# Half-array fp32 matmuls in two per-block stages: alternating column halves, or one half after the other

## The chip, the cores and the metric

The kernel runs on one core of a Trainium2 chip, as one launch. The metric is the device time of that core in microseconds (us). Three executions of the kernel before took 1834.51, 1838.33 and 1846.01 us; their median is 1838.33 us. The profiled execution is the one of 1846.01 us.

## The reference

One layer of a hybrid recurrent decoder is computed for a prompt of 1024 tokens and for 8 samples of one token, with shared weights. After an adaptive norm one dense projection feeds three groups of heads (HGRN2, Mamba-2 SSD, RWKV-7); their outputs are concatenated and projected, and a SwiGLU feed-forward layer follows. All of it is fp32. The change lies in two of the three head groups, in their output products:

```
# HGRN2, in chunks: o = (intra-chunk attention) v + (q exp(b)) S_enter
o_intra = jnp.einsum('bchts,bcshv->bcthv', att, v)
o_inter = jnp.einsum('bcthk,bchkv->bcthv', q * jnp.exp(b), s_enter)
o = o_intra + o_inter

# Mamba-2 SSD, in chunks of 128: y = (C B^T * decay) x dt + C h_enter exp(acum)
y_intra = jnp.einsum('bctsg,bctsgr,bcsgrp->bctgrp', cb, lmat, xdt)
y_inter = jnp.einsum('bctgn,bcgrpn,bctgr->bctgrp', Cm, h_enter, jnp.exp(acum))
y = y_intra + y_inter
```

HGRN2 has 4 heads of 64 x 64 here, Mamba-2 has 8 heads of 64 in 2 groups.

## The kernel before, in words

Each engine (TensorE `pe`, VectorE `dve`, ScalarE `act`, GpSimd `pool`, SyncE `sp`) has its own instruction list, written from shared plans; semaphores join them. TensorE runs its list in order.

The work has two plans. `PLAN1` holds the input projections and the RWKV-7 blocks, and `PLAN2` (lines 824 to 942) holds the Mamba-2 and HGRN2 blocks, the feed-forward layer and the output. The 1024 prompt tokens are cut into `NB` = 8 blocks of `BLK` = 128. For each block `PLAN2` lists the same items in order: `hg_att`, `hg_state`, `mb_decay`, `hg_o`, `hg_logits`, `mb_prod`, `hg_sq` and so on. Between them stand pieces of dense matmuls: in blocks 0 to 2 the modulation products (`ada`, line 1352), from block 3 on halves of the output projection and of the feed-forward layer (`FILL`, lines 1321 to 1323). After block 7 the list is nearly all dense.

Two of the items matter here, both on TensorE. `HP` = rows 0 to 63 and rows 64 to 127; a matmul whose output is `[HP[hp], ...]` uses one half of the array's columns, and one whose operands are `[HP[...], ...]` uses one half of its rows.

- Stage `o` of `hg` (lines 1674 to 1687): four matmuls of values by attention weights (`HVT`, `HAD`, line 1679: 128 rows, 64 columns of the array, 128 streamed columns), then sixteen of the state by the queries (`HSH`, `HQ`, line 1684: 64 rows, 64 columns, 32 streamed). All go into bank 1.
- Stage `prod` of `mb` (lines 1724 to 1740): for each of the eight heads, one matmul of `XD` and `MM` (line 1732: 128 rows, 64 columns, 128 streamed) and one of the state `STt` and `CE` (line 1735: 64 rows, 64 columns, 128 streamed), which adds into the same output. Heads with even number write rows 0 to 63 of their bank, those with odd number rows 64 to 127. Then two matmuls for the next state (line 1738, 256 streamed).

An fp32 matmul of these is one instruction in the list and two records in the trace (with one weight load each), so line 1732 has 8 x 8 = 64 instructions and 128 records.

On VectorE stage `prod` waits for the whole of these products, then forms `YS` (line 2983), the new state (3029, 3031) and `YS` times its gate (3034); after it stand the copy `HO` (2944) and the square `HT` (2946) of the HGRN2 output, for which TensorE's `hg_sq` (line 1690) waits. `MM` (line 3022), one of the inputs of `prod`, is the last link of the decay chain, which starts with line 1720 on TensorE ahead of stage `o`. Within the RWKV-7 stage `seq` (lines 1541 to 1552) stand pairs of matmuls of the same two kinds, at 64 streamed columns: line 1548 (64 rows, 64 columns) and line 1549 (128 rows, 64 columns) take turns, with one output per pair.

Of the kernel before, what the change touches and what calls it, by code (L numbers as in the profile page):

```python
# [39 lines left out]
P = 128  # L40
# [83 lines left out]
def step(steps, name, b=0):  # L124

    return b * len(steps) + steps.index(name) + 1
# [44 lines left out]
def kernel_program(nc, ins, outs):  # L171
# [83 lines left out]
    with ctx:  # L255
# [190 lines left out]
        XD = r2b.t("XD", [P, 8, 64])  # L446
# [4 lines left out]
        MM = r2b.t("MM", [P, 8, P])  # L451
        E2 = r2b.t("E2", [P, 4, P])
        CE = r2b.t("CE", [P, 4, P])
        STt = r2b.t("STt", [P, 4, 64])
# [294 lines left out]
        for i, u in enumerate(SPLIT):  # L749
# [3 lines left out]
            j = i - 1  # L753
# [499 lines left out]
        def _(pe):  # L1253
            mm = nc.tensor.matmul

            def turn(out, in_, n):
                return nc.tensor.transpose(out, in_, ident[0:n, 0:n])  # L1257
# [92 lines left out]
            def ada_mm(bank, a_, k, w, half=0):  # L1350

                return mm(bank[32 * a_:32 * a_ + 32, :], CT[:, k, :], w, start=(k == 0 and half == 0), stop=(k == KT - 1),
                          skip_group_check=True)
# [33 lines left out]
            for k in range(KT):  # L1387
                last = turn(BK8[7][:, k * 9:k * 9 + 9], C9[:, 0, k * P:(k + 1) * P], 9)
# [3 lines left out]
            for i in range(9):  # L1392
# [6 lines left out]
                if i in ADA_AT:  # L1399
                    k = ADA_AT.index(i)  # L1400
                    pe.wait_ge(ada_loaded[k], 16)
                    for a_ in range(4):
                        last = ada_mm(BK8[1], a_, k, ADAW[k][:, a_ * 512:(a_ + 1) * 512])
# [31 lines left out]
            HP = [slice(0, 64), slice(64, P)]  # L1435
# [195 lines left out]
            M0, M1, M2 = BK8[4:7]  # L1631

            def hg(stage, b):
                def V(name):
                    return hg_dve, step(HG_DVE, name, b)

                def A(name):
                    return hg_act, step(HG_ACT, name, b)

                HB = HB2[b % 2]  # L1640
                if stage == 'att':
                    pe.wait_ge(hgf_dve, step(HGF_DVE, 'factors', b))
                    if b:
                        pe.wait_ge(mb_act, step(MB_ACT, 'rs', b - 1))
                    if 0 < b <= 3:
                        pe.wait_ge(x_act, 9 + b)
                        pe.wait_ge(x_dve, 9 + b)
                    for j in range(2):
                        turn(H0[:, j * P:(j + 1) * P], HB[:, 4 + j, :], P)
                    for j in range(2):  # L1650
                        last = turn(H0[:, (2 + j) * P:(3 + j) * P], HD[:, 5, j, :], P)
                    last.then_inc(hg_pe, 1)

                    for hp, bank in ((0, H1), (1, H0)):
                        if hp:
                            pe.wait_ge(*A('turned'))
                        for j in range(2):
                            for lv in range(6):
                                for s in range(4):
                                    t = slice(32 * s, 32 * s + 32)  # L1660
                                    kk = HD[HP[hp], lv, j, t] if lv < 5 else HK[HP[hp], j, t]
                                    qq = HD[HP[hp], lv, j, t] if lv < 5 else HB[HP[hp], j, t]
                                    last = mm(bank[t, (lv * 2 + j) * 32:(lv * 2 + j) * 32 + 32], kk, qq, start=True,  # L1663
                                              stop=True)
                    last.then_inc(hg_pe, 1)
                elif stage == 'state':
                    pe.wait_ge(*A('v'))
                    pe.wait_ge(*V('masked'))
                    for j in range(2):
                        for hp in range(2):  # L1670
                            last = mm(H0[HP[hp], j * 256:j * 256 + 256], HKT[:, j, 64 * hp:64 * hp + 64],
                                      HVD[:, j, :, 64 * hp:64 * hp + 64], start=True, stop=True)
                    last.then_inc(hg_pe, 1)
                elif stage == 'o':
                    pe.wait_ge(*V('att'))
                    pe.wait_ge(*V('S'))
                    for j in range(2):
                        for hp in range(2):
                            mm(H1[HP[hp], j * P:(j + 1) * P], HVT[:, j, 64 * hp:64 * hp + 64], HAD[:, 2 * hp + j, :],
                               start=(j == 0), stop=False, skip_group_check=True)  # L1680
                    for j in range(2):
                        for s in range(4):
                            for hp in range(2):
                                last = mm(H1[HP[hp], j * P + 32 * s:j * P + 32 * s + 32], HSH[HP[hp], s, j, :],
                                          HQ[HP[hp], j, 32 * s:32 * s + 32], start=False, stop=True,
                                          skip_group_check=True)
                    last.then_inc(hg_pe, 1)
                elif stage == 'sq':
                    pe.wait_ge(*V('squared'))
                    mm(H1[:, 0:2 * BLK], headsum[:, :], HT[:, :, :].rearrange("p j t -> p (j t)"), start=True,  # L1690
                       stop=True).then_inc(hg_pe, 1)
                elif stage == 'x':
                    pe.wait_ge(*V('out'))
                    pe.wait_ge(mb_act, step(MB_ACT, 'rs', b))
                    turn_x(9 + b, XTOK2)

            def mb(stage, b):
                def V(name):
                    return mb_dve, step(MB_DVE, name, b)

                def A(name):
                    return mb_act, step(MB_ACT, name, b)

                if stage == 'turn':
                    if b:
                        pe.wait_ge(mb_dve, step(MB_DVE, 'S', b - 1))
                    else:
                        pe.wait_ge(xb_act, 6)
                        pe.wait_ge(pre_dve, PRE_DVE.index('es') + 1)
                        pe.wait_ge(pre_act, PRE_ACT.index('ed') + 1)  # L1710
                    t_ = slice(b * BLK, (b + 1) * BLK)
                    for t in range(4):
                        turn(M0[:, t * P:(t + 1) * P], XB[t][:, t_], P)
                    turn(M1[:, 0:P], XB[4][:, t_], P)
                    mm(M1[:, P:2 * P], XB[4][0:64, t_], XB[5][0:64, t_], start=True, stop=True)
                    mm(M2[:, 0:P], XB[4][64:P, t_], XB[5][64:P, t_], start=True, stop=True).then_inc(mbf_pe, 1)
                elif stage == 'decay':
                    pe.wait_ge(mbf_dve, step(MBF_DVE, 'cb', b))
                    for h in range(8):
                        last = mm((M2, M0)[h // 4][:, (h % 4) * P:(h % 4 + 1) * P],  # L1720
                                  DTA[:, b, h:h + 1].broadcast_to([P, P]), triu[:, :], start=True, stop=True)
                    last.then_inc(mb_pe, 1)
                elif stage == 'prod':
                    pe.wait_ge(*V('m'))
                    pe.wait_ge(mb_pool, step(MB_POOL, 'ce', b))
                    if b == 0:
                        pe.wait_ge(pre_pool, 1)
                    for j in range(4):
                        gr = j // 2
                        outs = [(M1, M2)[gr][HP[hp], (j % 2) * P:(j % 2 + 1) * P] for hp in range(2)]  # L1730
                        for hp in range(2):
                            mm(outs[hp], XD[:, 2 * j + hp, :], MM[:, 2 * j + hp, :], start=True, stop=False)
                        for hp in range(2):
                            h = (2 * j + hp) % 4
                            last = mm(outs[hp], STt[HP[gr], h, :], CE[HP[gr], h, :], start=False, stop=True)
                    last.then_inc(mb_pe, 1)
                    for gr in range(2):
                        last = mm(M0[HP[gr], 0:256], BT[:, 64 * gr:64 * gr + 64],
                                  XDE[:, 4 * gr:4 * gr + 4, :].rearrange("p h x -> p (h x)"), start=True, stop=True)
                    last.then_inc(mb_pe, 1)  # L1740
                elif stage == 'sq':
                    mb_norm_sum(A, mb_pe)
# [1470 lines left out]
```

## Time and profile before

| | |
|---|---|
| median of 3 executions | 1838.33 us (1834.51 to 1846.01) |
| profiled execution, own time | 1846.01 us |
| its span, first to last instruction | 1844.2 us |
| mean granted TensorE clock over the span | 0.923 |
| busy: TensorE, VectorE, ScalarE, GpSimd | 88%, 57%, 36%, 14% |
| chain that ended last: TensorE, VectorE, ScalarE | 69%, 17%, 8% |

The span and the time of the profiled execution differ by 1.8 us, which lies outside the instructions. A row of the views below names a line of the kernel, an engine, an operation, the output and inputs, the part of the array (rows*columns), the streamed operand, and how many records are merged in it. The granted clock is 1.00 at 2.4 GHz and 0.50 at 1.2 GHz.

### The profile page before, as it was taken

Reading aid. Unit: us, or ns where it says so; the run is one execution under the profiler, and the core shown is the slowest. Engines: PE = TensorE matmul, PEld = TensorE weight load, DVE = VectorE, ACT = ScalarE, POOL = GpSimd, SP = SyncE. Lnnn points to the kernel's source line nnn. Section 1 sums busy time; section 2 is a strip of 40 time slices with the busy share of each in tenths; the row PEclk is TensorE's granted clock in tenths of the full one; section 3 lists DMA queues with packets and bytes.
Section 4 is the critical chain, followed back from the end, with each engine's and each line's share of the span. In section 5 each row is a group of like instructions: output and inputs, shape, how many; then the busy total and the mean of one; then the engine's idle time right before and its main releaser. Section 6 shows DMA issues by size and latency. Waiting matters only on the chain.

```text
span 1844.2 us, 32572 instructions
## 1 busy us (share of the span) xinstructions
PE 1623.2 (88%) x13599; PEld 1477.5 (80%) x13599; DVE 1046.7 (57%) x2159; ACT 660.3 (36%) x1131; POOL 251.9 (14%) x331
## 2 busy tenths in 40 slices
PE   4799999879999766786988799999899999999995
PEld 2798888768888633475877799999899999999995
DVE  5513455676545365677667344576665556655554
ACT  2313333133233322333433244334444444433332
POOL 4411111111110120232333310100000000000000
PEclk9899999888899866787988899999999999999998
DMA  8111001110111244511222344444464535564451
GB/s 311 52 46 35 24 24 31 36 39 32 43 47 36 95 135 155 163 59 54 61 64 64 107 149 126 133 131 128 130 181 151 158 116 149 147 177 135 144 145 64
DMA packets 276426, 188.07 MB, mean 102 GB/s; under 512 B 7823, under 2 KB 264320, under 8 KB 275256
## 3 DMA queue, kind: packets, MB, share of 16 engines
q1 hardware_dynamic: 265602, 159.48, 29.0%
q0 software_dynamic: 7728, 23.27, 3.8%
q10 hardware_dynamic: 2950, 3.24, 0.5%
q8 instruction: 108, 1.77, 0.4%
q14 instruction: 38, 0.31, 0.1%
HBM read 172.82 MB, written 13.18 MB: 101 GB/s over the span
## 4 chain that ended last, share of the span: by engine, by line
PE 69%; DVE 17%; ACT 8%; issue 4%; DMA 2%; SPq 0%; POOL 0%; DVEq 0%; ACTq 0%; POOLq 0%
PE bank L1321 17%; PE bank L1322 17%; PE bank L1323 17%; PE bank L1257 3%; ACT WHI L1899 2%; DVE WLO L2373 1%; PE bank L1549 1%; PE bank L1548 1%; PE bank L1494 1%; PE bank L1487 1%; PE bank L1496 1%; PE bank L1343 1%; PE bank L1663 1%; PE bank L1431 1%; DMA ADAW<-in_w_ada 1%
## 5 line engine op out<-in xcount | busy, mean ns | idle before, releaser
L2373 DVE TENSOR_TENSOR WLO<-RAW,WHI 128x1024 fp32r<-128x1024 f32 (+4 forms) x235 | 247.1, 1052 | 268.2 <-ACT WHI L1899 266.5
L1899 ACT CAST WHI<-RAW 128x1024 fp32r<-128x1024 f32 (+4 forms) x294 | 266.3, 910 | 228.3 <-PE bank L1323 202.2
L1321 PE MATMUL bank<-HAH,WHI 128*128 128x384 f32 (+1 forms) x832 | 277.8, 334 | 10.1 <-DVE HAL L2554 4.6
L1322 PE MATMUL bank<-HAL,WHI 128*128 128x384 f32 (+1 forms) x832 | 274.0, 329 | 0.0
L1323 PE MATMUL bank<-HAH,WLO 128*128 128x384 f32 (+1 forms) x832 | 273.7, 329 | 0.0
L1321 PE MATMUL bank<-HHI,WHI 128*128 128x344 f32 x568 | 192.1, 338 | 10.7 <-DVE HLO L2590 6.6
L1073 POOL TENSOR_TENSOR WLO<-RAW,WHI 128x1024 fp32r<-128x1024 f32 (+1 forms) x59 | 125.0, 2121 | 455.3 <-ACT WHI L1899 455.3
L1322 PE MATMUL bank<-HLO,WHI 128*128 128x344 f32 x568 | 185.5, 327 | 0.0
L1321 PE MATMUL bank<-MIXR,WHI 128*128 128x384 f32 (+2 forms) x528 | 174.0, 330 | 12.9 <-DVE MIXR L2503 3.8
L1323 PE MATMUL bank<-HHI,WLO 128*128 128x344 f32 x568 | 185.2, 326 | 0.0
L1321 PEld LDWEIGHTS bank<-HAH,WHI 128*128 128x128 f32 x832 | 160.5, 193 | 14.2 <-issue 13.4
L1323 PE MATMUL bank<-MIXR,WLO 128*128 128x384 f32 (+2 forms) x528 | 171.5, 325 | 0.0
L1322 PE MATMUL bank<-MIXR,WHI 128*128 128x384 f32 (+2 forms) x528 | 171.3, 325 | 0.0
L1322 PEld LDWEIGHTS bank<-HAL,WHI 128*128 128x128 f32 x832 | 160.4, 193 | 0.1
L1323 PEld LDWEIGHTS bank<-HAH,WLO 128*128 128x128 f32 x832 | 160.0, 192 | 0.0
L1321 PE MATMUL bank<-HBH,WHI 128*128 128x320 f32 x416 | 131.5, 316 | 13.0 <-DVE WLO L2373 12.3
L1322 PE MATMUL bank<-HBL,WHI 128*128 128x320 f32 x416 | 129.1, 310 | 0.0
L1323 PE MATMUL bank<-HBH,WLO 128*128 128x320 f32 x416 | 129.1, 310 | 0.0
L1321 PEld LDWEIGHTS bank<-HHI,WHI 128*128 128x128 f32 x568 | 110.5, 195 | 15.0 <-issue 6.0
L1321 PEld LDWEIGHTS bank<-MIXR,WHI 128*128 128x128 f32 x528 | 101.6, 192 | 17.2 <-issue 15.2
L1322 PEld LDWEIGHTS bank<-HLO,WHI 128*128 128x128 f32 x568 | 110.4, 194 | 0.2
L1323 PEld LDWEIGHTS bank<-HHI,WLO 128*128 128x128 f32 x568 | 110.3, 194 | 0.0
(569 smaller groups left out, 2842.8 us busy)
## 6 DMA issues: line engine op xcount, KB each, us to landing
RAW<-in_w_gate SPq DMA_DIRECT2D x66, 512.0 KB, 4.0
RAW<-in_w_up SPq DMA_DIRECT2D x66, 512.0 KB, 4.0
RAW<-in_w_ada SPq DMA_DIRECT2D x32, 512.0 KB, 4.2
RAW<-in_w_in SPq DMA_DIRECT2D x26, 512.0 KB, 3.9
RAW<-in_w_out SPq DMA_DIRECT2D x24, 512.0 KB, 3.6
RAW<-in_w_down SPq DMA_DIRECT2D x32, 384.0 KB, 3.2
RAW<-in_w_down SPq DMA_DIRECT2D x32, 320.0 KB, 2.9
ADAW<-in_w_ada SPq DMA_DIRECT2D x8, 1024.0 KB, 20.3
```

What stands on the lines that cost most here:

```text
L1073: g.tensor_tensor(wlo[:, 0:nk, :], RAW[u % NRAW][:, 0:nk, :], whi[:, 0:nk, :].bitcast(F32), ALU.subtract).then_inc(w_lo, 1)
L1257: return nc.tensor.transpose(out, in_, ident[0:n, 0:n])
L1321: mm(bank[:, 0:w], whi[:, k, :], hi_k, start=(k == 0), stop=False)
L1322: mm(bank[:, 0:w], whi[:, k, :], lo_k, start=False, stop=False)
L1323: last = mm(bank[:, 0:w], wlo[:, k, :], hi_k, start=False, stop=(k == nk - 1))
L1343: mm(bank[:, 0:CH], whi[:, k, :], HHI[:, k, cols], start=(k == 0), stop=False)
L1431: mm(BK8[2 + v // 2][:, o:o + w], WL[:, j * P:(j + 1) * P], la[:, v, 0:w], start=True, stop=True)
L1487: last = mm(B0[HP[hp], jc * 64:jc * 64 + 64], AM[HP[hp], hp, jc, 64 * hp:64 * hp + 64], X[HP[hp], jc, :], start=True, stop=True)
L1494: mm(B1[HP[hp], jc * 64:jc * 64 + 64], Y[HP[hp], jc, :], PS[HP[hp], jc, :], start=True, stop=True)
L1496: last = mm(B3[HP[hp], jc * 64:jc * 64 + 64], PS[HP[hp], jc, :], Y[HP[hp], jc, :], start=True, stop=True)
L1899: a.copy(w_split(i)[0][:, 0:nk, :], RAW[u % NRAW][:, 0:nk, :]).then_inc(w_hi, 1)
L2373: v.tensor_tensor(wlo[:, 0:nk, :], RAW[u % NRAW][:, 0:nk, :], whi[:, 0:nk, :].bitcast(F32), ALU.subtract).then_inc(w_lo, 1)
```

## The change

The loops of the two stages are nested the other way. In stage `o` the half `hp` becomes the outermost loop, so that all matmuls of one half of the columns stand before those of the other. In stage `prod` each head's two matmuls follow each other directly, instead of the two `XD` matmuls of a pair of heads and then their two `STt` matmuls. The number of matmuls, their shapes, operands, banks and the waits around the stages stay as they are.

```
                 elif stage == 'o':
                     pe.wait_ge(*V('att'))
                     pe.wait_ge(*V('S'))
-                    for j in range(2):
-                        for hp in range(2):
+                    for hp in range(2):
+                        for j in range(2):
                             mm(H1[HP[hp], j * P:(j + 1) * P], HVT[:, j, 64 * hp:64 * hp + 64], HAD[:, 2 * hp + j, :],
                                start=(j == 0), stop=False, skip_group_check=True)
-                    for j in range(2):
-                        for s in range(4):
-                            for hp in range(2):
+                    for hp in range(2):
+                        for j in range(2):
+                            for s in range(4):
                                 last = mm(H1[HP[hp], j * P + 32 * s:j * P + 32 * s + 32], HSH[HP[hp], s, j, :],
                                           HQ[HP[hp], j, 32 * s:32 * s + 32], start=False, stop=True,
                                           skip_group_check=True)
...
-                    for j in range(4):
-                        gr = j // 2
-                        outs = [(M1, M2)[gr][HP[hp], (j % 2) * P:(j % 2 + 1) * P] for hp in range(2)]
-                        for hp in range(2):
-                            mm(outs[hp], XD[:, 2 * j + hp, :], MM[:, 2 * j + hp, :], start=True, stop=False)
-                        for hp in range(2):
-                            h = (2 * j + hp) % 4
-                            last = mm(outs[hp], STt[HP[gr], h, :], CE[HP[gr], h, :], start=False, stop=True)
+                    for h in range(8):
+                        j, hp, gr = h // 2, h % 2, h // 4
+                        out = (M1, M2)[gr][HP[hp], (j % 2) * P:(j % 2 + 1) * P]
+                        mm(out, XD[:, h, :], MM[:, h, :], start=True, stop=False)
+                        last = mm(out, STt[HP[gr], h % 4, :], CE[HP[gr], h % 4, :], start=False, stop=True)
```

TensorE's list before, in block 0, from the end of stage `o` into stage `prod`. `HQ`, `HSH` are stage `o`, `RAW` and `CT` a dense piece, and x2 means two instructions in a row that read alike:

```order
L1684 MATMUL bank1<-HQ_162,HSH_170 64x32 x16
L1352 MATMUL bank3<-RAW2_64,CT_57 32x256 x4
L1732 MATMUL bank5<-MM_212,XD_207 64x128 x2
L1735 MATMUL bank5<-CE_214,STt_215 64x128 x2
L1732 MATMUL bank5<-MM_212,XD_207 64x128 x2
L1735 MATMUL bank5<-CE_214,STt_215 64x128 x2
L1732 MATMUL bank6<-MM_212,XD_207 64x128 x2
```

The same place with the change, where lines 1732 and 1735 have become 1731 and 1732:

```order
L1684 MATMUL bank1<-HQ_162,HSH_170 64x32 x16
L1352 MATMUL bank3<-RAW2_64,CT_57 32x256 x4
L1731 MATMUL bank5<-MM_212,XD_207 64x128
L1732 MATMUL bank5<-CE_214,STt_215 64x128
L1731 MATMUL bank5<-MM_212,XD_207 64x128
L1732 MATMUL bank5<-CE_214,STt_215 64x128
L1731 MATMUL bank5<-MM_212,XD_207 64x128
L1732 MATMUL bank5<-CE_214,STt_215 64x128
L1731 MATMUL bank5<-MM_212,XD_207 64x128
L1732 MATMUL bank5<-CE_214,STt_215 64x128
L1731 MATMUL bank6<-MM_212,XD_207 64x128
```

Before, the list changes between the two kinds after every second matmul, eight groups in a block; with the change it does so after every one, sixteen groups. The sixteen matmuls of stage `o` read alike in the list in both kernels; only which half each of them addresses has moved: 0, 1, 0, 1 and so on before, eight times 0 and then eight times 1 with the change. No other engine's list is moved.

## Rows read from the trace of the kernel before

**Rows 1.** The eight blocks: PE, PEld, DVE, ACT, POOL busy; PEclk, DMA share, GB/s.

```profile
660.00:1035.00 375.00, 294.25 (x3267) 229.70 (x3268) 246.67 (x648) 129.17 (x225) 102.84 (x67) 0.81 0.32 98
```

**Rows 2.** Sums over `prod`, lines 1732 and 1735, blocks 0, 4, 5, 7: PE busy, PEclk; sum of all.

```profile
672.30:677.29 4.99, 4.99 (x33) 0.50 0.05 19
...
852.04:857.03 4.99, 4.99 (x34) 0.50 0.06 17
907.56:910.50 2.94, 2.94 (x34) 1.00 0.30 91
...
1010.20:1013.14 2.94, 2.94 (x34) 1.00 0.30 89
sum 30.69, PE 30.69; mean PE 3.84
```

**Rows 3.** TensorE in order of time, block 7, end of `prod`: start, us.

```profile
1012.77 0.44 PE L1735 MATMUL bank<-CE,STt 64*64 64x128 f32 x4
1013.14 0.65 PE L1738 MATMUL bank<-XDE,BT 128*64 128x256 f32 x4
1013.72 0.45 PE L1321 MATMUL bank<-HAH,WHI 128*128 128x384 f32 x1
```

**Rows 4.** The same of block 0, start and end of `prod`; idle before in brackets.

```profile
672.30 0.69 PE L1732 MATMUL bank<-MM,XD 128*64 128x128 f32 x4 [3.12 <-DVE MM L3022]
...
672.93 0.69 PE L1735 MATMUL bank<-CE,STt 64*64 64x128 f32 x4
...
677.29 1.12 PE L1738 MATMUL bank<-XDE,BT 128*64 128x256 f32 x4
...
678.34 1.08 PE L1352 MATMUL bank<-RAW,CT 128*32 128x256 f32 x8
```

**Rows 5.** TensorE in order of time in two RWKV-7 stages, lines 1548, 1549.

```profile
477.86 0.33 PE L1548 MATMUL bank<-AR,ST 64*64 64x64 f32 x2
478.12 0.33 PE L1549 MATMUL bank<-AM,UV 128*64 128x64 f32 x2
...
479.92 0.65 PE L1343 MATMUL bank<-HHI,WHI 128*128 128x344 f32 x1
...
411.26 0.47 PE L1549 MATMUL bank<-AM,UV 128*64 128x64 f32 x2
411.67 0.47 PE L1548 MATMUL bank<-PR,ST 64*64 64x64 f32 x2
```

**Rows 6.** TensorE in order of time, block 7, stage `o`.

```profile
1004.19 0.66 PE L1679 MATMUL bank<-HAD,HVT 128*64 128x128 f32 x8
1004.78 1.12 PE L1684 MATMUL bank<-HQ,HSH 64*64 64x32 f32 x32
1005.83 0.45 PE L1321 MATMUL bank<-HAH,WHI 128*128 128x384 f32 x1
```

**Rows 7.** The same, line 1464, eight matmuls with the half in the outer loop.

```profile
603.08 1.71 PE L1464 MATMUL bank<-PR,BK 64*128 64x128 f32 x16
```

**Rows 8.** VectorE at `YS`: who it waited for in all; then three blocks in time.

```profile
  PE bank L1735: 25.8, 5
...
857.64 1.11 DVE L2983 SCALAR_TENSOR_TENSOR YS<-XB,PAR,bank 128x128 f32<-128x128 f32 x4
...
861.94 4.32 DVE L2491 SCALAR_TENSOR_TENSOR HAL<-MIX,MOD,HAH 128x384 fp32r<-128x384 f32 x8 [1.80 <-ACT HAH L1984]
...
912.08 1.11 DVE L2983 SCALAR_TENSOR_TENSOR YS<-XB,PAR,bank 128x128 f32<-128x128 f32 x4
...
1014.38 1.11 DVE L2983 SCALAR_TENSOR_TENSOR YS<-XB,PAR,bank 128x128 f32<-128x128 f32 x4
```

**Rows 9.** Sums over a run of lines 1548 and 1549, and what follows it: PEclk.

```profile
477.86:479.92 2.06, 2.06 (x21) 1.52 (x17) 0.58 (x2) 0.00 (x0) 0.00 (x0) 1.00 0.03 8
480.00:490.10 10.10, 10.10 (x52) 8.12 (x52) 1.59 (x5) 0.00 (x0) 0.00 (x0) 0.50 0.00 0
226.73:228.59 1.86, 1.86 (x19) 1.39 (x16) 0.58 (x2) 0.00 (x0) 0.00 (x0) 1.00 0.05 13
```

## The prediction

> **What bounds the kernel now.** I start with the shares on the page (table above): TensorE is busy 88% of the span, VectorE 57%, and TensorE's lines make up 69% of the chain that ended last. So TensorE's list, which runs in order, is the first thing to look at. The sums over the stretch of the eight blocks [rows 1] show what is different there: in 375.0 us TensorE is busy 294.3 us and its granted clock is 0.81, against 0.923 over the whole span. Here TensorE waits for others and they wait for it, block by block. The third view is the time of the changed stage itself, taken from its first matmul to the first of line 1738 [rows 2]. Each row has the stage wholly busy, and its length depends on the clock alone: 4.99 us at 0.50 (blocks 0, 1 and 4), 2.94 us at 1.00 (blocks 3, 5, 6 and 7). The sum of all eight is 30.69 us, which leaves 3.96 us for block 2, where the clock falls inside the stage. The fourth view is VectorE at `YS`, the first instruction that needs the stage's result: it stood idle for TensorE in five blocks, 25.8 us in all [rows 8]. Those are blocks 0, 1, 2, 3 and 6; in 4, 5 and 7 it had other work. So in most blocks any lengthening of the stage goes straight into the chain TensorE, VectorE, TensorE.
>
> **Stage `prod`: the price of one group.** Before, the stage is eight groups of two matmuls (four records each); with the change it is sixteen groups of one. The total of matmuls is the same, so the question is whether a group of one is cheaper than a group of two.
> A group of two with 128 streamed columns takes 2.94 / 8 = 0.367 us at full clock and 4.99 / 8 = 0.624 us at half clock [rows 2]; in order of time it is 1012.77 to 1013.14 [rows 3] and 672.30 to 672.93 [rows 4].
> A group of one is not in this stage, but the RWKV-7 stage has just this pattern, lines 1548 and 1549 in turn: eight groups from 477.86 to 479.92, 0.257 us each at full clock, and 411.26 to 411.67 = 0.41 us at half clock [rows 5]. They stream only 64 columns. To compare, I take the columns off the group of two. The two matmuls of line 1738 stream 256 columns and take 1013.14 to 1013.72 = 0.58 us [rows 3], 0.21 more than those with 128; so 64 columns are worth 0.105 us and a group of two with 64 columns would take 0.367 - 0.105 = 0.26 us. The group of one took 0.257. At half clock line 1738 takes 677.29 to 678.34 = 1.05 us [rows 4], 0.43 more than 0.624, so a group of two with 64 columns would take 0.624 - 0.21 = 0.41 us, and the group of one took 0.41.
> Both say the same: the second matmul of a group, which uses the other half of the columns, costs nothing, and a group costs its full price with one matmul in it. Sixteen groups then take twice as long as eight.
> The bounds: at best a group of one costs half a group of two (nothing lost, +0 us); at worst it costs the same. Rows 5 stand at the second end, and I take it.
> By block: 0 and 1, +5.0 each (half clock); 2, whose 3.96 us are 1.5 us at full clock (4 groups) and 2.5 us at half (4 groups), gets 4 groups at full and 12 at half, 1.5 + 7.5 = 9.0, so +5.0; 4, +5.0; 3, 5, 6, 7, +2.9 each. Together 20.0 + 11.6 = 31.6 us.
>
> **Stage `o`: one switch of halves.** The first four matmuls take 1004.19 to 1004.78 = 0.59 us, the other sixteen 1004.78 to 1005.83 = 1.05 us, in which the two halves each do eight steps side by side, 0.13 us per step [rows 6]. With the change the eight steps of one half stand before the eight of the other. Run strictly one after the other they would add 1.05 us. But line 1464 has its halves (of the rows there) in the outer loop already: its 16 records, at 0.105 us of streaming each, would need 1.7 us for the streams alone, with the start of the first and the way of the last through the array on top; it took 1.71 in all [rows 7]. So something at the seam lies side by side, and I take it as one to two steps. That leaves 6 of 8 steps, +0.8 us. For the first four matmuls, with two per half, the seam covers nearly all, and I take 0. The bounds for the whole stage are 0 (all still side by side) and +1.6 us (none, both parts doubled).
> The Trainium skill, "TensorE: Matmul & The Clock Gate", Part 3, "The mechanism", has matmuls start and end in program order without exception. By that rule the other half could not begin before the last matmul of the first half has begun, and the stage would gain 1.1 us rather than 0.8, an estimate from that page and the steps above; over the blocks where it counts this would be 1.5 us more. Rows 7 are shorter than such an order gives, so the trace leans the other way.
> In blocks 0 to 2 this costs nothing: TensorE waits 3.12 us at the head of `prod` for `MM` of VectorE [rows 4], which comes from line 1720, ahead of stage `o`. That cover goes from 3.1 to 2.3 us. From block 3 on there is no such wait, dense work stands between, and the 0.8 us count: 5 x 0.8 = 4.0 us.
>
> **What of it is absorbed.** In block 4 `YS` starts at 857.64, 0.6 us after the stage ended [rows 2, 8], and behind it VectorE waits 1.80 us more for ScalarE's `HAH` [rows 8], which does not depend on the stage. So of the 5.0 us about 0.5 + 1.8 = 2.3 are taken up there. In block 5 `YS` starts at 912.08, the stage ended at 910.50: 1.5 us of slack after 0.1 us of handing over. In block 7 it is 1014.38 against 1013.14, 1.1 us. Together 4.9 us. In the others nothing takes it up: VectorE was idle, and TensorE's later waits in the block (`HT` at line 1690, ScalarE's square at line 1748) are for results that come from `YS` and move with it. What is late next is `YS`, then `HO` and `HT`. Nothing on the queues of SyncE or GpSimd is issued by these instructions. After block 7 the list is nearly all dense, so the shift is carried to the end.
>
> **The sum.** 31.6 + 4.0 - 4.9 = 30.7 us. On the profiled execution, span 1844.2 and time 1846.0 us, that gives 1876.7. The median of the runs is 7.7 us lower, so the forecast for the median is 1838.3 + 30.7 = 1869 us.
>
> **Rivals.**
> *The halves still run side by side (not slower).* If TensorE took the next head's matmul for the free half while the first head's second matmul waits, pairs would form again and `prod` would stay at 30.7 us, +0. It would have to pass a matmul of the other kind. For it: rows 7, where matmuls of the second half do start before the first half is through. Against it: those are all of one kind, and rows 5, with both kinds in turn and the halves alternating just as they will here, show no overlap at all. It decides if a group with one matmul takes under 0.2 us at full clock. Time 1838 to 1842 us.
> *The clock falls in the longer stage.* At full clock the stage would grow to 5.9 us in which only half of the columns is ever in use. The nearest rows are two-sided [rows 9]: the run 226.73 to 228.59 was granted 1.00, while after the run 477.86 to 479.92 the clock was 0.50 for 10.1 us, though TensorE had been idle just before that run. If it falls in blocks 3, 5, 6 and 7, half of the stage costs 8 x (0.624 - 0.367) = 2.1 us more and a few us of the dense work behind run at half rate, +1.5 us or more: about +3.5 to +5 per block, 14 to 20 us in all. Time 1883 to 1889 us.
> *The clock rises in the longer stage, or more is absorbed.* TensorE stands less idle in blocks 0, 1, 2 and 4. If the clock rose halfway, the stage would take 5.0 + 2.9 = 7.9 us instead of 10.0, and some 3 us of work behind it would gain 1.5: -3.6 us each, -14 us, so about +16 us and 1854. Against it: rows 4 have the stage busy throughout at half clock, and it stayed there.
>
> **How the numbers follow.** I give the forecast 0.62, the fall of the clock 0.18, the rise or further absorption 0.13, and the halves side by side 0.07. The measurement tells about 1%, 18.4 us, from no change. The forecast is 12 us over that; of its 0.62 I leave 0.02 under it, for the spread of the runs (11.5 us before). The fall is wholly over it, 0.18. Of the third case a little, 0.01, is over it. So slower by over 1% 0.79. Within 1% lie the rest of the third case and most of the last, 0.19, and 0.02 is left for faster. The range reaches down to 1850, which takes in most of the third case, and up to 1889, which takes in the fall of the clock.
>
> **What would show it.** Right: the stage's length from its first matmul to line 1735 (1738 before) is near 5.9 us at clock 1.00 and 10.0 at 0.50; each merged row holds two records instead of four, 0.36 us apart; `YS` waits for TensorE about 8 to 10 us in blocks 0 to 2; stage `o` lasts 0.8 us longer; the wait for `MM` at the head of the stage shrinks by as much in blocks 0 to 2; from block 7 on everything is the same, 31 us later. Wrong: a stage of about 3 us (halves side by side), a clock of 0.50 in or behind the stage in blocks 3, 5, 6 or 7 (or 1.00 in 0, 1 and 4), or a total growth of TensorE's stages by 30 us with a span that grows by much less, which would mean that VectorE's own work sets these blocks.

## The result and the profile after

The kernel with the change takes 1868.59 us in the median of 4 runs (1856.07 to 1875.66), against 1836.42 us before (4 runs, 1825.63 to 1846.01). The two medians differ by 32 us. All 21 runs that were made with the change have a median of 1864.88 us (1856.07 to 1875.66). The ratio is 1.0157 with a 95% interval of 1.0124 to 1.0193: 23 to 35 us more, 29 us at the ratio itself. The forecast was 31 us more, and the forecast time 1869 us.

The stage `prod`, line 1731 to line 1735 in the new numbers, with TensorE's busy time, records and granted clock, over all eight blocks:

```profile
661.59:671.31 9.72, 9.72 (x33) 0.51 0.07 28
...
745.70:754.55 8.85, 8.85 (x33) 0.58 0.06 24
800.47:806.24 5.77, 5.77 (x33) 1.00 0.15 46
853.74:863.61 9.87, 9.87 (x34) 0.50 0.04 13
912.71:918.48 5.77, 5.77 (x33) 1.00 0.29 88
968.12:973.90 5.78, 5.78 (x34) 1.00 0.63 180
1022.94:1028.71 5.77, 5.77 (x33) 1.00 0.30 89
sum 61.39, PE 61.39; mean PE 7.67
```

Beside [rows 2] every length has nearly doubled (in block 2 it went from 3.96 to 8.85): 5.77 us against 2.94 at full clock, 9.87 against 4.99 at half. The sum went from 30.69 to 61.39 us. In order of time, the start of the stage in blocks 0 and 3, and stage `o` in block 7:

```profile
661.59 0.54 PE L1731 MATMUL bank<-MM,XD 128*64 128x128 f32 x2 [2.20 <-DVE MM L3019]
662.06 0.69 PE L1732 MATMUL bank<-CE,STt 64*64 64x128 f32 x2
...
800.47 0.43 PE L1731 MATMUL bank<-MM,XD 128*64 128x128 f32 x2
800.83 0.43 PE L1732 MATMUL bank<-CE,STt 64*64 64x128 f32 x2
...
1016.18 0.66 PE L1679 MATMUL bank<-HAD,HVT 128*64 128x128 f32 x8
1016.78 1.84 PE L1684 MATMUL bank<-HQ,HSH 64*64 64x32 f32 x32
1018.55 0.45 PE L1321 MATMUL bank<-HAH,WHI 128*128 128x384 f32 x1
```

A row now merges two records where it merged four in [rows 3, 4], and the next row starts after the same 0.36 us. Half the work goes through in a group, for the price of a whole one. In stage `o` the first four matmuls take 0.60 us, as in [rows 6], and the other sixteen 1.77 us against 1.05. The wait for `MM` ahead of `prod` is 2.20 us, against 3.12 in [rows 4].

VectorE at `YS`, the same answer as the first row of [rows 8]:

```profile
  PE bank L1732: 53.9, 8
```

It waited for TensorE in eight blocks instead of five, 53.9 us instead of 25.8. The 28.1 us between them are idle time that the longer stage put in front of this instruction.

The two profiled executions, however, differ by only 15.0 us in span (1859.2 and 1844.2). The sums over the stretch ahead of block 0's `prod`, from there to block 7's, and behind the stage, first of the kernel after:

```profile
0.00:661.59 661.59, 565.97 (x5579) 0.93 0.20 65
661.59:1022.94 361.35, 296.84 (x3064) 0.82 0.28 86
1028.71:1859.20 830.49, 775.18 (x4927) 0.98 0.47 137
```

and of the kernel before:

```profile
0.00:672.30 672.30, 576.73 (x5578) 0.91 0.20 64
672.30:1010.20 337.90, 266.47 (x3064) 0.81 0.30 91
1013.14:1844.20 831.06, 777.08 (x4928) 0.98 0.47 137
```

The stretch behind is the same within 0.6 us. The middle stretch is 23.5 us longer. With the stage of block 7 and what stands behind it, the kernel takes 25.7 us more from the start of `prod` in block 0 to the end. The stretch ahead, in which nothing was changed, was 10.7 us longer before, at a lower clock (0.91 against 0.93). Whether that first part is chance is asked below, in e9 and e10.

### The profile page after: what moved, and what is told of

It reads as the page before. It is cut to its first block, busy times and chain, and to the rows that moved or that the text cites. A ratio compares the mean times of both kernels' runs of the same rounds, so it can differ in the third digit from the quotient of the medians.

```text
span 1859.2 us, 32572 instructions
## 1 busy us (share of the span) xinstructions
PE 1643.8 (88%) x13599; PEld 1485.9 (80%) x13599; DVE 1049.0 (56%) x2159; ACT 660.3 (36%) x1131; POOL 249.2 (13%) x331
## 3 DMA queue, kind: packets, MB, share of 16 engines
q8 instruction: 108, 1.77, 0.4%
## 4 chain that ended last, share of the span: by engine, by line
PE 70%; DVE 17%; ACT 7%; issue 3%; DMA 2%; SPq 0%; POOL 0%; DVEq 0%; ACTq 0%; POOLq 0%
PE bank L1321 17%; PE bank L1322 16%; PE bank L1323 16%; PE bank L1257 3%; ACT WHI L1896 2%; PE bank L1731 2%; PE bank L1732 2%; DVE WLO L2370 1%; PE bank L1549 1%; PE bank L1548 1%; PE bank L1494 1%; PE bank L1464 1%; ACT L1883 1%; PE bank L1343 1%; PE bank L1496 1%
## 5 line engine op out<-in xcount | busy, mean ns | idle before, releaser
L1321 PE MATMUL bank<-HHI,WHI 128*128 128x344 f32 x568 | 190.9, 336 | 10.1 <-DVE HLO L2587 6.0
```

Source lines behind the costliest of these rows:

```text
L1321: mm(bank[:, 0:w], whi[:, k, :], hi_k, start=(k == 0), stop=False)
```

## The experiments

My theory: what TensorE pays for is a group, by which I mean the matmuls between two turns from one kind (128*64) to the other (64*64). A group costs a fixed price, in which matmuls of the other half of the columns are free and further ones of the same half cost their stream. The rivals were that only the number of turns counts, that a matmul must wait because it adds to an output still being written, and that stage `o` or the clock carries much of the cost.

**e1: the new order in `prod` alone.** Stage `o` as before, and this:

```
-                    for j in range(4):
-                        gr = j // 2
...
+                    for h in range(8):
+                        j, hp, gr = h // 2, h % 2, h // 4
+                        out = (M1, M2)[gr][HP[hp], (j % 2) * P:(j % 2 + 1) * P]
+                        mm(out, XD[:, h, :], MM[:, h, :], start=True, stop=False)
+                        last = mm(out, STt[HP[gr], h % 4, :], CE[HP[gr], h % 4, :], start=False, stop=True)
```

> Stage prod as in the change, stage o as before. Theory A (a group between two turns of kind costs its full price with one matmul in it): the stage from its first matmul to line 1738 takes 5.8 us at full clock and 9.9 at half, TensorE's sum over the eight blocks 61 us instead of 30.7, and the kernel is 22 to 30 us slower than before, nearly all of the change. Rival (the change's cost comes mostly from stage o, or from the clock): under 10 us slower.

Ratio 1.0163 (1.0135 to 1.0191), 25 to 35 us more, 30 us at the ratio. Within the intervals the whole cost of the change is in this part. The stage has the lengths of the kernel after, 62.6 us over the eight blocks:

```profile
664.16:674.03 9.87, 9.87 (x33) 0.50 0.03 11
802.31:808.08 5.77, 5.77 (x33) 1.00 0.28 83
```

**e2: the new order in stage `o` alone.** `hp` outermost in lines 1677 and 1681, `prod` as before.

> Stage o as in the change, stage prod as before. Theory A: the stage from line 1679 to the end of line 1684 takes 2.4 us instead of 1.7 in every block, in blocks 0 to 2 covered by the wait for MM, which shrinks by 0.7, so +3.5 us for the kernel at most, inside the spread of the runs. Rival (strict order of matmuls at the seam of the halves): the stage takes 2.8 us and the kernel +5.5 us. Rival (o carries a large part of the change's cost): +10 us or more.

Ratio 1.001 (0.999 to 1.0031), from 2 us less to 6 us more. Block 7, and the head of `prod` in block 0:

```profile
997.76 0.67 PE L1679 MATMUL bank<-HAD,HVT 128*64 128x128 f32 x8
998.36 1.84 PE L1684 MATMUL bank<-HQ,HSH 64*64 64x32 f32 x32
1000.13 0.45 PE L1321 MATMUL bank<-HAH,WHI 128*128 128x384 f32 x1
...
663.67 0.69 PE L1732 MATMUL bank<-MM,XD 128*64 128x128 f32 x4 [2.17 <-DVE MM L3022]
```

The stage is 0.7 us longer, 997.76 to 1000.13 = 2.37 us against 1.64 in [rows 6], and the waits for `MM` in blocks 0 to 2 fell from 9.4 to 7.0 us. The first four matmuls did not become longer (0.60 us against 0.59), so the seam between the halves hides them completely. A strict order of matmuls at the seam is refuted by that: with two matmuls per half the second half would have begun one matmul later. The single records of line 1684 show it too (they do not name their half, but their spacing tells it). In block 7 of the kernel after, the sixteen records of the first half start 58 ns apart from 1016.78 on, and the first of the second half starts at 1017.504 us, 7 ns behind the thirteenth, which is the first of the seventh matmul. So the ninth matmul in the list started ahead of the eighth, and two of the eight steps lie side by side.

**e3: groups of two, both in one half.** Heads 0 and 2, then 1 and 3, and so on; eight groups as before:

```
+                    for a_ in range(4):
+                        gr, hp = a_ // 2, a_ % 2
+                        for jj in range(2):
+                            h = 4 * gr + 2 * jj + hp
+                            mm((M1, M2)[gr][HP[hp], jj * P:(jj + 1) * P], XD[:, h, :], MM[:, h, :], start=(jj == 0), stop=False,
+                               skip_group_check=True)
...
```

> Stage prod with eight groups of two matmuls as before, but both matmuls of a group in the same half of the columns (heads 0 and 2, 1 and 3, 4 and 6, 5 and 7). Theory A (the second matmul is free only in the other half, in the same half it adds its stream of 0.21 us): 8 x (0.367 + 0.21) = 4.6 us at full clock, 8.4 at half, kernel 12 to 17 us slower than before. Rival B (only the number of turns between the kinds counts): 2.9 and 5.0 us, kernel within 5 us of before.

Ratio 1.0083 (1.0058 to 1.0108), 15 us more. The stage in a block at half and in one at full clock, and two of its groups in time:

```profile
664.57:672.92 8.35, 8.35 (x33) 0.50 0.04 17
804.04:808.68 4.64, 4.64 (x34) 1.00 0.16 48
...
804.04 0.65 PE L1732 MATMUL bank<-MM,XD 128*64 128x128 f32 x4
804.62 0.65 PE L1736 MATMUL bank<-CE,STt 64*64 64x128 f32 x4
```

The same number of turns and of matmuls per group as before, and yet 0.58 us per group instead of 0.367. The second matmul costs its 0.21 us when it is in the same half. (With the order, the `start` flags change in e3, e4, e5 and e7; in e6 and in the change they stay.) So it is not the number of turns alone; the halves do run side by side in the kernel before, and the change gives that up too.

**e4: two groups of eight.** One turn in the stage. All eight `XD` matmuls, then all eight of the state:

```
+                    for h in range(8):
+                        j, hp, gr = h // 2, h % 2, h // 4
+                        mm((M1, M2)[gr][HP[hp], (j % 2) * P:(j % 2 + 1) * P], XD[:, h, :], MM[:, h, :], start=(j % 2 == 0),
+                           stop=False, skip_group_check=True)
+                    for h in range(8):
...
```

> Stage prod as two groups of eight: all eight XD matmuls, halves in turn, then all eight state matmuls, halves in turn; one turn of kind in the stage instead of seven before and fifteen in the change. Theory A (a group costs 0.367 us at full and 0.624 at half clock, and each further matmul in the same half 0.21 and 0.43): 2 x (0.367 + 3 x 0.21) = 2.0 us at full clock, 3.8 at half. Rival (the groups of two cost nothing extra, the stage is bound by its streams of 16 x 0.21 us): 2.9 us or more. Kernel within 8 us of before, since the stage shrinks by about 1 us a block.

One run, 1832.7 us. In block 3:

```profile
792.67 1.09 PE L1730 MATMUL bank<-MM,XD 128*64 128x128 f32 x16
793.70 0.68 PE L1734 MATMUL bank<-CE,STt 64*64 64x128 f32 x16
794.31 0.65 PE L1738 MATMUL bank<-XDE,BT 128*64 128x256 f32 x4
```

The stage takes 1.64 us, and my number was 2.0; the rival, a stage bound by its streams at 2.9 us, is refuted. The first group is as worked out, 1.03 us for four matmuls per half. The second, of the smaller kind, takes only 0.61 us, the price of two per half.

**e5: the same, the quarters in turn.** The second loop runs over `(0, 1, 4, 5, 2, 3, 6, 7)`.

> As e4, but the second group in the order 0, 1, 4, 5, 2, 3, 6, 7, so that its 64*64 matmuls use the four quarters of the array in turn. Theory A with independent quarters: first group 1.0 us, second 0.367 + 0.21 = 0.58, together 1.6 us at full clock and 3.0 at half. If only the halves of the columns are independent: 2.0 and 3.8 us. Kernel 0 to 10 us faster than before.

Ratio 0.9965 (0.994 to 0.9989), 2 to 11 us faster. The stage:

```profile
662.56:665.53 2.97, 2.97 (x33) 0.50 0.09 34
786.16:787.78 1.62, 1.62 (x33) 1.00 0.33 96
```

It is 1.62 us, as expected for independent quarters of the array, but e4 had the same without the new order. The matmuls of heads 4 and 5, which use the other rows, started beside those of heads 0 and 1 there (the first four starts lie within 33 ns), although heads 2 and 3, which had to wait for the quarters of heads 0 and 1, stood ahead of them in the list.

**e6: the order of the change, with one kind only.** The state matmuls use all 128 rows and thereby add the other group's head. This is the one kernel that computes another `y`:

```
-                        last = mm(out, STt[HP[gr], h % 4, :], CE[HP[gr], h % 4, :], start=False, stop=True)
+                        last = mm(out, STt[:, h % 4, :], CE[:, h % 4, :], start=False, stop=True)
```

> Stage prod in the order of the change, but the second matmul of each head also uses all 128 rows (it adds the state product of the other group's head, so y is a different sum); both matmuls are then of one kind. Theory A (what costs 0.15 to 0.2 us per group is the turn between 128*64 and 64*64): no such gap, the stage takes between 1.9 us (halves side by side) and 3.5 us (one after the other) at full clock instead of 5.8, and the kernel is within 8 us of before, on either side. Rival C (the wait comes from the second matmul adding to the output that the first is still writing): the stage stays at 5.8 us and the kernel 22 to 30 us slower.

Ratio 0.9983 (0.9956 to 1.001), 8 us less to 2 us more. Block 3:

```profile
793.15 0.45 PE L1731 MATMUL bank<-MM,XD 128*64 128x128 f32 x4
793.42 0.40 PE L1732 MATMUL bank<-CE,STt 128*64 128x128 f32 x4
793.64 0.44 PE L1731 MATMUL bank<-MM,XD 128*64 128x128 f32 x4
...
794.95 0.65 PE L1735 MATMUL bank<-XDE,BT 128*64 128x256 f32 x4
```

The list is the one of the change, each head's two matmuls directly behind each other and adding to one output, and the stage takes 1.80 us instead of 5.77. The rows merge four records again: two heads run side by side. So neither the order nor the adding costs anything; the turn between the kinds does, and it is also what keeps the halves apart.

**e7: the same grouping in the RWKV-7 stage `seq`.** Lines 1548 and 1549 stood one matmul per group already [rows 5]. Now all four of one, then all four of the other:

```
+                            mm(B3[HP[hp], jc * 64:jc * 64 + 64], STS[c][HP[hp], j, :], AR[HP[hp], jc, 1 - hp, :],
+                               start=(j == 0), stop=False, skip_group_check=True)
+                    for j in range(2):
+                        for hp in range(2):
+                            jc = 2 * j + c
+                            last = mm(B3[HP[hp], jc * 64:jc * 64 + 64], UV[:, jc, 64 * hp:64 * hp + 64],
...
```

> The same grouping in the RWKV-7 stage seq: its four matmuls of line 1548 first, halves in turn, then its four of line 1549, two groups instead of eight, sixteen times in the kernel; stages o and prod as before. Theory A: a group of four (two per half, 64 columns) takes 0.257 + 0.105 = 0.36 us at full clock, so 0.7 us instead of 2.06, and 1.2 instead of 3.2 at half clock; TensorE's sum falls by 21 to 32 us and the kernel, where VectorE waits for this result, by 12 to 28 us. Rival (in this phase VectorE's chain hides it): within 5 us of before.

Ratio 0.9859 (0.9801 to 0.9917), 15 to 37 us faster than before, 26 us at the ratio. One of the sixteen places:

```profile
461.63 0.45 PE L1547 MATMUL bank<-AR,ST 64*64 64x64 f32 x8
462.01 0.45 PE L1552 MATMUL bank<-AM,UV 128*64 128x64 f32 x8
462.39 0.43 PE L1343 MATMUL bank<-HHI,WHI 128*128 128x344 f32 x1
```

461.63 to 462.39 = 0.76 us, against 477.86 to 479.92 = 2.06 in [rows 5]. Summed over the sixteen places, TensorE's time there fell from 41.1 to 15.1 us (each from the first matmul to the first of the next line).

**e8: e5 and e7 together.**

> e5 and e7 together, stage o as before. Theory A: the two gains add, 15 to 35 us faster than before. Rival (the stages' gains are given back in waits for VectorE, as e6 hints: 9.7 us less of TensorE's time there, 3 us of the kernel's): under 10 us faster.

Ratio 0.984 (0.9793 to 0.9887), 21 to 38 us faster than before: 1809.64 us in the median, against 1838.68 for before in the same comparison and 1868.59 for the change. This is the version that beats both. Whether the 5 us between it and e7 (1815.06) are real is open; the intervals overlap. In its profile, `prod` sums to 16.9 us over the blocks.

**e9 and e10: both kernels once more, for a second profile each.**

> The kernel before, for a second profile. In the two profiles at hand the change costs 15 us, in the medians 32. If the missing part is chance (TensorE's clock in the stretch ahead of block 0, which ended at 672.3 us in the profile of before and between 661.6 and 669.5 in the six others with the same code there), this profile has block 0's stage prod start near 664 us and the same 30.7 us of stage prod. If the stretch ahead of block 0 is really shorter with the change, it starts near 672 again.

> The kernel with the change, for a second profile. Chance: block 0's stage prod starts between 660 and 670 us as in the others, its sum over the blocks is 61 us again, and from its start in block 0 to the end the kernel takes 25 to 34 us more than before. If the change really takes less than its stages grow (absorbed in the blocks), that difference stays under 22 us here too.

1843.17 us before, 1865.84 us after; one more run of the kernel before beside them took 1831.64 us. The sums over the stretches, of e9:

```profile
0.00:664.23 664.23, 568.56 (x5579) 0.92 0.20 65
664.23:1005.62 341.39, 268.16 (x3063) 0.82 0.30 90
```

and of e10:

```profile
0.00:669.15 669.15, 572.22 (x5578) 0.92 0.20 64
669.15:1026.46 357.31, 294.03 (x3063) 0.82 0.28 87
```

The stretch ahead of block 0 was chance: 664 us without the change and 669 with it, the reverse of the first pair. But the growth is not passed on whole. From the start of block 0's `prod` to the end it is 1177.2 us in e9 and 1194.9 in e10, 17.7 us more, where I had said 25 to 34 for chance and under 22 for absorption. With the first pair's 25.7 the two pairs give about 22 us, while the ratio gives 23 to 35. Other profiles agree with the pairs: the same stretch takes 1175.8 us in e7 and 1175.6 in e2, whose stage `prod` is that of before, and 1190.2 in e1.

## Why the prediction was right, and where it was not

**A group costs its full price with one matmul in it.** Right in size: 5.77 and 9.87 us against the 5.9 and 10.0 named in the prediction. The stage's sum grew by 30.7 us (31.6 predicted; that the forecast for the whole kernel was 30.7 too is a coincidence). The price came from the comparison of lines 1548 and 1549 with line 1738 [rows 3 to 5], and e3 and e6 show the mechanism under it: a turn between the kinds holds everything back, and within a group only the halves are free of each other. e1 shows that within the intervals this part is the whole cost.

**Stage `o`.** +0.8 us was predicted and +0.73 came, with the two steps at the seam that the prediction had taken. The 4.0 us for the kernel could not be told from 0 (e2: -2 to +6 us). The cover ahead of `prod` shrank as said, in block 0 from 3.12 to 2.20 us. But the prediction said that from block 3 on all of it counts, and in block 6 it does not. Behind the stage TensorE waits there for `XTA`, before and after:

```profile
953.51 0.44 PE L1321 MATMUL bank<-MIXR,WHI 128*128 128x384 f32 x1 [1.65 <-DVE XTA L2446]
...
962.21 0.69 PE L1321 MATMUL bank<-MIXR,WHI 128*128 128x384 f32 x1 [0.94 <-DVE XTA L2443]
```

The wait fell by as much as the stage grew, so of this stage only blocks 3, 4, 5 and 7 count, 4 x 0.73 = 2.9 us and not 4.0. The rule of the Trainium skill, "TensorE: Matmul & The Clock Gate", Part 3, "The mechanism", that matmuls keep program order without exception, is not borne out: the first four matmuls of stage `o` take 0.60 us in either nesting, the ninth of line 1684 starts ahead of the eighth (e2), and e4 is as short as e5.

**The rival of the halves side by side** fell, as weighed: each group has two records. e6 shows when it would have been right, namely if both matmuls were of one kind.

**The clock.** It did not fall in the stage in any of blocks 3, 5, 6 and 7; all four have 1.00. It did not rise in the stage in blocks 0, 1 and 4 either. The third rival, a rising clock or more absorbed, to which I gave 0.13, had a point in both of its halves, as the next part shows. Over blocks 0 to 7, TensorE's busy time grew by 30.4 us in the first pair and 25.9 us in the second, while its stages there, `prod` in seven blocks and `o` in seven, grew by 33.0 and 33.9 us. So 3 to 8 us of the growth came back as faster other work, some of it in block 0.

**What is absorbed: this step failed.** Predicted were 4.9 us in blocks 4, 5 and 7, and "in the others nothing takes it up". A good point to measure at is line 1748 (1745 with the change), where TensorE waits in every block for ScalarE's `T`, which comes from `YS`. From the start of `prod` to there, blocks 0 to 7 grew by 4.7, 4.9, 4.9, 2.8, 2.6, 1.6, 2.8 and 2.8 us in the first pair, 27.1 of the stage's 30.7. So 3.6 us are taken up on the way. In block 4 it is 2.3 us, as predicted: VectorE came to `YS` 0.6 us after the stage had ended, and TensorE's wait for `HT` at line 1690 fell from 8.96 to 6.61. In block 5 it is 1.2 us. In block 7 nothing is taken up, although `YS` had 1.2 us of slack there, because TensorE's own list came to line 1690 with next to no idle time before it in either kernel: line 1748 starts at 1022.37 us, 12.17 after `prod`, and with the change at 1037.94, 15.00 after it.

The large miss is in block 0, between its line 1748 and the next `prod`. The sums over this stretch, before and after:

```profile
687.32:712.39 25.07, 16.26 (x332) 0.79 0.64 205
...
681.34:700.00 18.66, 14.06 (x333) 0.98 0.79 257
```

In e9 it is 25.07 us too, and in e10 19.23. So 5.8 to 6.4 us come back here, although stage `o` of block 1, which lies in the stretch, is 0.73 us longer. Before, TensorE stops in the middle of the matmuls of line 1663, a stage of block 1, for something that the profile does not show ("issue"), and its clock is 0.50 for 6.2 us behind that:

```profile
698.33 0.49 PE L1663 MATMUL bank<-HD 64*32 64x32 f32 x20 [4.08 <-issue]
...
698.33:704.50 6.17, 5.95 (x106) 0.50 0.49 141
```

The idle time stands at the same matmul of the list in the nine profiles whose `prod` takes at most 8.4 us in block 0 (before, e2 to e9): 3.0 to 4.7 us in eight of them, and 1.09 us in e3, whose stage is the longest of the nine (8.35 us). It is gone in the three with a stage of 9.7 to 9.9 us there (after, e10, e1). A likely cause, which no run tested, is that the instructions themselves came late. In the trace of the kernel before, a packet of the instruction queue starts at 695.97 us, 2.4 us before TensorE goes on; with the change one had come at 683.72, and TensorE passed that matmul at 688.13 without stopping.

With these terms the sum is 30.7 + 2.9 - 3.6 - 6.1 = 24 us. The profiles, from block 0's `prod` to the end, have 25.7 and 17.7; the stages in this stretch had grown by 35.8 and 36.7 (`prod` in eight blocks, `o` in seven), so 10.1 and 19.0 us did not reach the end, against 6.5 in the prediction (4.9, and 1.6 of stage `o` under the wait for `MM` in blocks 1 and 2). The ratio allows 23 to 35 us and has 29 in its middle. Why it lies above the profiles stays open; single executions of either kernel spread over about 20 us. The price of a group was right, but what the kernel takes up was sized too small. By these terms the forecast of 31 us should have been some 7 us too high, so that it came so near the 32 us of the medians is at least in part luck.

**Shorter is not the mirror of longer.** e5 took 12.3 us out of the stage (30.7 to 18.4 over the blocks) and gained 6 us; e6 took 9.7 and gained 3. In blocks 4, 5 and 7, `YS` did not wait for TensorE even before, and some 4.7 of e5's 12.3 us lie in these three. A stage can be on the path to one side only.

## What to carry to other kernels

When small matmuls of different array shapes follow each other, put all of one shape first and let the halves or quarters take turns within it. Alternating shapes per output costs a turn each time and undoes the packing as well; here 0.36 us per matmul of which 0.21 is its stream. A pattern that stands elsewhere in the same trace, like lines 1548 and 1549, can price such a change to a few per cent, and it is worth asking whether that other place has the fault already: mending it was worth 26 us, nearly as much as the change cost. And look for idle time of the engine that sets the pace even where no view names what it waited for. It can take up a delay that comes ahead of it, as in block 0 here, where 6 us went.

## What the runs showed of the hardware that was not expected

- Matmuls of one kind find a free half or quarter by themselves, past one or two that stand ahead in the list and wait for their own. In e6 each head's two matmuls stand together and the halves still alternate, 1.80 us for sixteen; in e4 two quarters are found behind four heads of the others, 0.61 us for eight.
- The turn between 128*64 and 64*64 comes at nearly the same 0.15 us over a matmul's own stream at full clock whether a group has one matmul or two per column half: 0.36 less 0.21 in the kernel after, 0.58 less 0.42 in e3. For eight matmuls in e4 it is 1.03 less 0.85 = 0.18 us (four streams of 0.21).
- In the seams of stage `o`, eight matmuls of one half cost 0.73 us more when the other half's stand behind them instead of between, less than the 1.05 us that the whole part took before: two of the eight steps, of two records each at 58 ns, lie side by side.
- At one place in the middle of the short matmuls of line 1663, TensorE stood idle for 4.1 and 3.8 us in the two profiles of the kernel before, and not at all where the stage `prod` of the block ahead was 4.7 us longer.
